# Moving the semaphore waits of attention score matmuls four TensorE instructions earlier

## The chip, the cores and the metric

The kernel runs as one program on the 8 cores of one Trainium2 chip, each core on its own data: a core takes one half of the sequence of one of four batch entries. The metric is the device time of the slowest core in microseconds. In every core five engines work on their own instruction streams and wait for each other by semaphores: TensorE (PE, matmuls into PSUM; its weight loads are shown apart as PEld), ScalarE (ACT, activations such as the exponential), VectorE (DVE), GpSimd (POOL) and SyncE (SP); the last two issue the DMAs here.

## The reference

The reference is a decoder layer: a sparse attention with three branches beside a short gated convolution, merged by gates and added to the input. What matters here is the attention with selected key blocks and the attention in a window, for 16 heads in 4 groups, 128 queries at a time:

```python
# branch 1, per group and block of queries: all key tiles up to the diagonal, blocks not selected masked
s = jnp.einsum('bqghd,bgqnkd->bgqhnk', qc, kg) * SCALE
p = masked_softmax(s, mask)
o_sel = jnp.einsum('bgqhm,bgqmd->bqghd', p, vg)
# branch 2: the last 5 key tiles (a window of 512)
s = jnp.einsum('bnqghd,bnkgd->bnghqk', qb, k_band) * SCALE
p = masked_softmax(s, mask)
o_win = jnp.einsum('bnghqk,bnkgd->bnqghd', p, v_band)
o_attn = gb[:, :, 0] * o_cmp + gb[:, :, 1] * o_sel + gb[:, :, 2] * o_win
```

## The kernel before

A core first norms and transposes its input, projects keys and values, then queries, does the attention, and then the gates, the convolution, the merge and the output projection. Barriers between the engines stand before and after the attention, so its length goes into the whole as it is.

The program is written out in Python in the order of issue. `Prog.op` appends an instruction to the list of its engine and works out from the tiles that it reads and writes which other engines' instructions it must wait for; a wait that an engine has already made is left out. `Prog.emit` then writes each engine's list, each instruction's waits right before it. So an engine's order is that of the Python code, and an engine that waits does not go on to what stands behind. `mm` (line 327 is its matmul; all matmuls but the first transposes have this line) is the helper for TensorE.

The attention runs over 32 units: 4 groups of heads times 8 blocks of 128 queries. A unit has 9 to 16 items of branch 1 (one for each key tile of 128 keys) and 5 items of branch 2, that is 14 to 21 items, each count in 4 units. An item has three parts, made by `branch_items`:

- `S(b)`: the score matmuls into PSUM bank `b`, all four heads at once (512 columns). Branch 1 has two, keys times queries and the mask of selected blocks, and a third one for the diagonal tile. Branch 2 has one, and a second for the first and the last tile.
- `E(b, p)`: one exponential on ScalarE (line 630) from bank `b` to the buffer `pT[p]`.
- `PV(p)`: four matmuls of 129 columns, one for each head, from `pT[p]` and the values into the banks 2 and 3 (branch 1) or 4 and 5 (branch 2).

Scores have two banks, used in turn, and `pT` has three buffers. The loop at the end of `attention` issues S and E of items 0 and 1, and then, for item i, S and E of item i+2 and PV of item i. S of item i+2 writes the bank that E of item i reads, so its first matmul waits for that E on ScalarE. PV of item i needs the same E, so that the wait before S(i+2) covers it. After item 3 the deferred transposition of the unit before is issued (`o_transpose`: four matmuls into a score bank and a copy on ScalarE, line 677). A unit begins and ends with small matmuls for the selection mask (`selb_transpose`, line 597 on ScalarE) and for the compressed branch (`cmp_pv`).

Of the kernel before, what the change touches and what calls it, by code (L numbers as in the profile page):

```python
# [13 lines left out]
S = 2048  # L14
# [36 lines left out]
class Prog:  # L51
# [16 lines left out]

    def op(self, eng, fn, reads=(), writes=(), dma_slot=None, ndma=1):
        waits = {}  # L70
# [18 lines left out]
        for src, v in waits.items():  # L89
            ck[src] = max(ck.get(src, 0), v)  # L90
            if isinstance(src, str):
                pc = self.ops[src][v - 1]["clock"]
                for s2, v2 in pc.items():
                    if s2 != eng:
                        ck[s2] = max(ck.get(s2, 0), v2)
        lst.append(dict(fn=fn, waits=waits, tok=tok, clock=dict(ck), dma_slot=dma_slot, ndma=ndma))
        for k in reads:
# [28 lines left out]
    def emit(self, final_wait_slots=()):  # L126
# [11 lines left out]
        with contextlib.ExitStack() as st:  # L138
# [5 lines left out]

            def run(e, engobj):
                for i, r in enumerate(self.ops[e]):
                    for src, v in r["waits"].items():
                        if isinstance(src, str):
                            engobj.wait_ge(esem[src], rank[(src, v)])  # L149
                        else:  # L150
                            engobj.wait_ge(dsem[src[1]], 16 * v)
                    if r["fn"] is None:
                        assert (e, i + 1) not in rank
                        continue
                    ins = r["fn"](engobj)
                    if r["dma_slot"] is not None:
                        insl = ins if isinstance(ins, (list, tuple)) else [ins]
                        assert len(insl) == r["ndma"]
                        for x in insl:
                            x.then_inc(dsem[r["dma_slot"]], 16)  # L160
                        assert (e, i + 1) not in rank
                    elif (e, i + 1) in rank:
                        ins.then_inc(esem[e], 1)
# [25 lines left out]
def build_program(dbg=None):  # L189
# [17 lines left out]
    with contextlib.ExitStack() as st:  # L207
# [31 lines left out]
        op = pg.op  # L239
# [85 lines left out]

        def mm(out, lhsT, rhs, start, stop, reads, writes):
            op("pe", lambda e: e.matmul(out, lhsT=lhsT, rhs=rhs, start=start, stop=stop, skip_group_check=True),  # L327
               reads=reads, writes=writes)

# [184 lines left out]
        def attention(_):  # L514
# [85 lines left out]
            def branch_items(u, br):  # L600
# [6 lines left out]
                for ki, kt in enumerate(kts):  # L607
                    def S(b, g=g, qt=qt, kt=kt, br=br, ql=ql, par=par):
                        ps = psb[b][:, 0:512].rearrange("p (h q) -> p h q", h=4)
                        rq = qT[:, 4 * g:4 * g + 4, qt * 128:(qt + 1) * 128]  # L610
                        qk = [("qT", 4 * g + h) for h in range(4)]
                        if br == 1:
                            diag = kt == ql
                            mm(ps, kTb[:, g, kt * 128:(kt + 1) * 128], rq, True, False, [("kTb", g)] + qk, [("ps", b)])
                            mm(ps, Emat[:, kt, :], selbT[:, par, :].unsqueeze(1).to_broadcast([128, 4, 128]),
# [4 lines left out]
                        else:  # L620
                            lo = kt == ql
                            hi = kt == ql - 4
                            mm(ps, kwT[:, g, (kt - 4) * 128:(kt - 3) * 128], rq, True, not (lo or hi),
                               [("kwT", g)] + qk, [("ps", b)])
                            if lo or hi:
# [60 lines left out]
            for u in range(32):  # L686
# [16 lines left out]
                for j in range(min(2, len(its))):  # L703
                    its[j][0][0](slots[j][0])
                    its[j][0][1](slots[j][0], slots[j][1])
                for i, (it, fin) in enumerate(its):
                    if i + 2 < len(its):
                        its[i + 2][0][0](slots[i + 2][0])
                        its[i + 2][0][1](slots[i + 2][0], slots[i + 2][1])
                    it[2](slots[i][1])  # L710
                    if fin is not None:
                        fin()
                    if i == 3 and deferred:
                        deferred.pop()()
                if deferred:
                    deferred.pop()()
# [306 lines left out]
```

## Time and profile before

| | |
|---|---|
| time, median of 2 runs | 2567.15 us (2446.18 and 2688.12) |
| profiled execution, its own time | 2446.96 us |
| its span on the slowest core (core 5) | 2445.2 us (all cores: 2436.9 to 2445.2) |
| TensorE busy | 2175.5 us, 89% |
| ScalarE busy | 709.7 us, 29% |
| VectorE busy | 571.8 us, 23% |

The page of the profile has a line for each engine with its busy time, its share of the span and its count of instructions, and lines that cut the span into 40 slices and give the busy share in tenths. A view by windows gives the same for chosen stretches, with the granted clock of TensorE (1.00 is 2.4 GHz, 0.50 is 1.2 GHz). A view by groups gives mean durations and the idle time of the engine before an instruction. A timeline gives instructions in order of time; equal ones in a row are merged (x4: four of them, with the time from the first's start to the last's end). Matmuls overlap in it: the next one starts before the one before has ended.

### The profile page before, as it was taken

The page shows a single profiled execution, that of the slowest core. Times are in us where ns is not written, and L with a number is a line of the kernel's source. Part 1 is how long each engine was busy: PE and PEld are TensorE (multiplying, and loading weights), DVE is VectorE, ACT ScalarE, POOL GpSimd, SP SyncE. Part 2 cuts the span into 40 slices and gives each one's busy share as a digit, 9 for nine tenths or more (in the row PEclk, how much of TensorE's full clock was granted, in tenths as well). Part 3 has the DMA queues.
Part 4 walks back from the last instruction along what each step waited for, and adds up shares of the span by engine and source line. Part 5 has one row for each costly group of instructions (what it writes and reads, how often), then busy time and mean ns, then how long its engine had stood idle before and what let it go on. Part 6 is the DMA issues. An engine that isn't in the chain of part 4 may idle for free.

```text
span 2445.2 us, 34615 instructions; the slowest of 8 cores (2436.9 to 2445.2 us)
## 1 busy us (share of the span) xinstructions
PE 2175.5 (89%) x13200; PEld 1160.6 (47%) x13200; DVE 571.8 (23%) x1619; ACT 709.7 (29%) x1155; POOL 188.9 (8%) x217
## 2 busy tenths in 40 slices
PE   2499999998978888888889999999999999999593
PEld 1345454784434444444444444444444444444483
DVE  3400000120034343434311233332221111111124
ACT  5710101001167777777742101111111110000003
POOL 0000000001100000000001111111111111111010
PEclk9995959999999999999999999999999999999797
DMA  9333333425600000000026556556655656666754
GB/s 214 131 35 35 35 35 35 44 30 70 86 1 1 1 2 1 1 1 1 1 35 85 71 70 82 74 69 79 77 69 70 84 72 77 78 74 82 189 73 152
DMA packets 224177, 148.22 MB, mean 61 GB/s; under 512 B 6160, under 2 KB 219408, under 8 KB 219792
## 3 DMA queue, kind: packets, MB, share of 16 engines
q0 software_dynamic: 218832, 110.30, 37.3%
q1 hardware_dynamic: 5184, 35.70, 4.2%
q8 instruction: 109, 1.79, 0.3%
q14 instruction: 52, 0.43, 0.1%
HBM read 247.89 MB, written 8.39 MB: 105 GB/s over the span
## 4 chain that ended last, share of the span: by engine, by line
PE 83%; ACT 8%; issue 4%; DMA 4%; DVE 1%; ACTq 0%; SPq 0%; POOL 0%; DVEq 0%; POOLq 0%
PE psum L327 83%; ACT sb_pT L630 3%; DMA sb_pan<-w_o 2%; DMA sb_R<-xctx 2%; ACT sb_hnT L377 1%; ACT sb_R L353 1%; ACT sb_hnT L677 1%; ACT sb_KV L883 1%; ACT sb_expT L528 0%; DMA sb_pan<-w_in 0%; ACT sb_selbT L597 0%; ACTq L149 0%; DVE sb_R L361 0%; DVE sb_hnT L907 0%; DVE sb_hnT L891 0%
## 5 line engine op out<-in xcount | busy, mean ns | idle before, releaser
L327 PE MATMUL psum<-sb_hnT,sb_pan 128*128 128x512 bf16 x5568 | 1220.8, 381 | 12.2 <-DMA sb_pan<-w_in 9.3
L327 PEld LDWEIGHTS psum<-sb_hnT,sb_pan 128*128 128x128 bf16 x5568 | 544.7, 98 | 670.1 <-issue 28.4
L630 ACT ACTIVATE sb_pT<-psum,sb_cA 128x512 bf16<-128x512 f32 x560 | 375.4, 687 | 99.5 <-PE psum L327 97.1
L327 PE MATMUL psum<-sb_R,sb_KV 128*128 128x512 bf16 x560 | 212.0, 379 | 54.5 <-ACT sb_pT L630 18.9
L327 PEld LDWEIGHTS psum<-sb_KV,sb_pT 128*128 128x128 bf16 x2240 | 167.8, 97 | 128.3 <-issue 21.0
L327 PE MATMUL psum<-sb_KV,sb_pT 128*128 128x129 bf16 x2240 | 214.7, 220 | 15.6 <-ACT sb_pT L630 15.6
L302 POOL DMA_DIRECT2D sb_pan<-w_in x77 | 67.4, 875 | 1650.0 <-PE psum L327 1038.8
L327 PE MATMUL psum<-sb_selbT,sb_cB 128*128 128x512 bf16 x400 | 151.8, 379 | 0.3 <-ACT sb_selbT L597 0.3
L842 ACT ACTIVATE sb_KV<-psum,sb_cA 128x512 f32<-128x512 f32 x64 | 44.0, 687 | 366.4 <-PE psum L327 366.4
L327 PE MATMUL psum<-sb_pan,sb_KV 128*128 128x256 bf16 x1024 | 114.8, 276 | 29.0 <-DMA sb_pan<-w_o 27.1
L854 DVE TENSOR_TENSOR sb_KV<-psum,sb_KV 128x512 f32<-128x512 f32 x64 | 44.3, 692 | 376.0 <-PE psum L327 376.0
L327 PE MATMUL psum<-sb_KV,sb_pan 128*128 128x127 bf16 x512 | 121.4, 407 | 2.2 <-ACT sb_KV L409 2.2
L327 PEld LDWEIGHTS psum<-sb_pan,sb_KV 128*128 128x128 bf16 x1024 | 101.5, 99 | 42.6 <-issue 29.8
L820 ACT ACTIVATE sb_KV<-psum,sb_cA 128x512 f32<-128x512 f32 x32 | 22.0, 687 | 318.8 <-PE psum L327 318.8
L327 PE MATMUL psum<-sb_R,sb_pan 128*128 128x512 bf16 x512 | 111.8, 379 | 0.0
L327 PEld LDWEIGHTS psum<-sb_R,sb_KV 128*128 128x128 bf16 x560 | 53.9, 96 | 114.1 <-issue 110.3
L372 PE MATMUL psum<-sb_cB,sb_R 128*128 128x128 bf16 x256 | 29.8, 309 | 81.2 <-DVE sb_R L361 65.6
L327 PE MATMUL psum<-sb_pan,sb_hnT 128*128 128x256 bf16 (+1 forms) x1024 | 101.2, 261 | 0.0
L327 PEld LDWEIGHTS psum<-sb_pan,sb_hnT 128*128 128x128 bf16 x1024 | 91.0, 98 | 10.4
L409 ACT ACTIVATE sb_KV<-psum,sb_cA 128x512 bf16<-128x512 f32 x60 | 41.2, 687 | 172.1 <-PE psum L327 172.1
L647 DVE TENSOR_SCALAR sb_sm<-psum 128x2 f32<-128x2 f32 x128 | 17.7, 159 | 261.7 <-PE psum L327 261.7
L327 PEld LDWEIGHTS psum<-sb_R,sb_pan 128*128 128x128 bf16 x512 | 50.2, 98 | 60.3
(108 smaller groups left out, 1225.2 us busy)
## 6 DMA issues: line engine op xcount, KB each, us to landing
sb_pan<-w_in POOLq DMA_DIRECT2D x152, 512.0 KB, 8.8
sb_R<-xctx SPq DMA_DIRECT2D x16, 1024.0 KB, 6.3
sb_pan<-p_attn POOLq DMA_DIRECT2D x16, 512.0 KB, 9.0
sb_pan<-p_conv POOLq DMA_DIRECT2D x16, 512.0 KB, 8.9
sb_pan<-w_o POOLq DMA_DIRECT2D x16, 512.0 KB, 7.5
sb_hnT<-xctx SPq DMA_DIRECT2D x8, 1024.0 KB, 21.7
out<-sb_hnT SPq DMA_DIRECT2D x8, 1024.0 KB, 3.9
sb_pan<-w1k POOLq DMA_DIRECT2D x4, 512.0 KB, 10.2
```

The costliest lines, as they stand in the source:

```text
L302: op("pool", lambda e: [e.dma_start(out=pan[s][:, 0:8, 0:ncols], in_=v[:, 0:8, :]), e.dma_start(out=pan[s][:, 8:16, 0:ncols], in_=v[:, 8:1 ...
L327: op("pe", lambda e: e.matmul(out, lhsT=lhsT, rhs=rhs, start=start, stop=stop, skip_group_check=True), reads=reads, writes=writes)
L353: op("act", lambda e, tt=tt, x_=x_: e.activation(out=sq, in_=x_, func=AF.Square, accum_out=stat[:, tt:tt + 1]), reads=[("xb", tt % 2)], wr ...
L372: op("pe", lambda e, pv=pv, k8=k8, kc=kc, xn_=xn_: e.transpose(out=pv[:, k8 * 128:(k8 + 1) * 128], in_=xn_[:, kc * 128:(kc + 1) * 128], id ...
L377: op("act", lambda e, pv=pv, k8=k8, tt=tt: e.activation(out=hnT[:, k8, tt * 128:(tt + 1) * 128], in_=pv[:, k8 * 128:(k8 + 1) * 128], func= ...
L409: op("act", lambda e: e.activation(out=dst[:, t, t0 - tshift:t0 - tshift + n], in_=ps, func=AF.Identity, bias=bias_col(seg, t)), reads=[(" ...
L630: op("act", lambda e: e.activation(out=pT[p][:], in_=psb[b][:, 0:512], func=AF.Exp, bias=cA[:, CA_KV + kt:CA_KV + kt + 1], scale=SCALE), r ...
L677: op("act", lambda e: e.activation(out=oT[:, 4 * g:4 * g + 4, qt * 128:(qt + 1) * 128], in_=psb[b][:, 0:512].rearrange("p (h q) -> p h q", ...
L820: op("act", lambda e: e.activation(out=zs[zi], in_=ps, func=AF.Silu, bias=bias_col("zc", c)), reads=[("ps", b), "cA"], writes=[("zs", zi)])
L842: op("act", lambda e: e.activation(out=gbuf[:, ct, ci, :], in_=ps, func=AF.Sigmoid, bias=bias_col(seg, j)), reads=[("ps", b), "cA"], write ...
L854: op("dve", lambda e: e.tensor_tensor(out=gbuf[:, ct, ci, :], in0=ps, in1=gbuf[:, ct, ci, :], op=ALU.mult), reads=[("ps", b), (seg, ct, ci ...
L883: op("act", lambda e, qt=qt: e.activation(out=wk[:, 0:2048], in_=resid[:, qt, :], func=AF.Square, accum_out=stat[:, 48 + qt:49 + qt]), rea ...
```

## The change

`op` and `mm` get an argument `hoist`. In `emit`, the waits of an instruction with `hoist=4` are not written before it but before the instruction that stands four places earlier in the same engine's list, ahead of that one's own waits. Only the first score matmul of an item uses it, and only from the loop at the end of `attention`, for items from 3 on (i of at least 1), except right after a transposition. The four instructions before such a score matmul are the four PV matmuls of item i-1. Which instructions run, and in what order, stays the same on every engine.

```diff
@@ emit
             def run(e, engobj):
+                pre = {}
                 for i, r in enumerate(self.ops[e]):
-                    for src, v in r["waits"].items():
+                    h = r.get("hoist", 0)
+                    if h and r["waits"]:
+                        pre.setdefault(max(0, i - h), []).append(r["waits"])
+                for i, r in enumerate(self.ops[e]):
+                    wl = list(pre.get(i, []))
+                    if not r.get("hoist", 0):
+                        wl.append(r["waits"])
+                    merged = {}
+                    for w in wl:
+                        for src, v in w.items():
+                            merged[src] = max(merged.get(src, 0), v)
+                    for src, v in merged.items():
                         if isinstance(src, str):
                             engobj.wait_ge(esem[src], rank[(src, v)])
@@ branch_items
-                    def S(b, g=g, qt=qt, kt=kt, br=br, ql=ql, par=par):
+                    def S(b, hoist=0, g=g, qt=qt, kt=kt, br=br, ql=ql, par=par):
...
-                            mm(ps, kTb[:, g, kt * 128:(kt + 1) * 128], rq, True, False, [("kTb", g)] + qk, [("ps", b)])
+                            mm(ps, kTb[:, g, kt * 128:(kt + 1) * 128], rq, True, False, [("kTb", g)] + qk, [("ps", b)], hoist=hoist)
...
-                               [("kwT", g)] + qk, [("ps", b)])
+                               [("kwT", g)] + qk, [("ps", b)], hoist=hoist)
@@ attention
+                broke = False
                 for i, (it, fin) in enumerate(its):
                     if i + 2 < len(its):
-                        its[i + 2][0][0](slots[i + 2][0])
+                        its[i + 2][0][0](slots[i + 2][0], hoist=(4 if (i >= 1 and not broke) else 0))
                         its[i + 2][0][1](slots[i + 2][0], slots[i + 2][1])
+                    broke = False
                     it[2](slots[i][1])
                     if fin is not None:
                         fin()
                     if i == 3 and deferred:
                         deferred.pop()()
+                        broke = True
```

On TensorE, at the start of unit 1, this stands before the change: S(2), PV(0), S(3), PV(1), S(4). `sb_R,sb_KV` are queries and keys (the first score matmul), `sb_selbT,sb_cB` the mask, `sb_KV,sb_pT` the values and the exponentials' output (PV); `s_act` is a wait for ScalarE, `s_dve` one for VectorE.

```order
L327 MATMUL psum<-sb_R,sb_KV 128x512 [waits s_act]
L327 MATMUL psum<-sb_selbT,sb_cB 128x512
L327 MATMUL psum<-sb_KV,sb_pT 128x129 [waits s_dve]
L327 MATMUL psum<-sb_KV,sb_pT 128x129
L327 MATMUL psum<-sb_KV,sb_pT 128x129 [waits s_dve]
L327 MATMUL psum<-sb_KV,sb_pT 128x129
L327 MATMUL psum<-sb_R,sb_KV 128x512 [waits s_act]
L327 MATMUL psum<-sb_selbT,sb_cB 128x512
L327 MATMUL psum<-sb_KV,sb_pT 128x129 x4
L327 MATMUL psum<-sb_R,sb_KV 128x512 [waits s_act]
```

S(2), S(3) and S(4) each wait for ScalarE, and PV(1) waits for nothing. At the same place on TensorE stands now:

```order
L339 MATMUL psum<-sb_R,sb_KV 128x512 [waits s_act]
L339 MATMUL psum<-sb_selbT,sb_cB 128x512
L339 MATMUL psum<-sb_KV,sb_pT 128x129 [waits s_act,s_dve]
L339 MATMUL psum<-sb_KV,sb_pT 128x129
L339 MATMUL psum<-sb_KV,sb_pT 128x129 [waits s_dve]
L339 MATMUL psum<-sb_KV,sb_pT 128x129
L339 MATMUL psum<-sb_R,sb_KV 128x512
L339 MATMUL psum<-sb_selbT,sb_cB 128x512
L339 MATMUL psum<-sb_KV,sb_pT 128x129 [waits s_act]
L339 MATMUL psum<-sb_KV,sb_pT 128x129 x3
L339 MATMUL psum<-sb_R,sb_KV 128x512
```

The waits of S(3) and S(4) have gone to the first matmul of PV(0) and of PV(1); on PV(0) it stands ahead of a wait for VectorE that was there already. S(2) keeps its wait. Further on in unit 1, around the transposition (`sb_cB,sb_obf`), TensorE has before: S(5), PV(3), the transposition, S(6), PV(4), S(7).

```order
L327 MATMUL psum<-sb_R,sb_KV 128x512 [waits s_act]
L327 MATMUL psum<-sb_selbT,sb_cB 128x512
L327 MATMUL psum<-sb_KV,sb_pT 128x129 x4
L327 MATMUL psum<-sb_cB,sb_obf 128x128 [waits s_dve,s_act]
L327 MATMUL psum<-sb_cB,sb_obf 128x128 [waits s_dve] x3
L327 MATMUL psum<-sb_R,sb_KV 128x512
L327 MATMUL psum<-sb_selbT,sb_cB 128x512
L327 MATMUL psum<-sb_KV,sb_pT 128x129 x4
L327 MATMUL psum<-sb_R,sb_KV 128x512 [waits s_act]
```

S(7) waits here for the transposition's copy on ScalarE. After the change the same stretch on TensorE is:

```order
L339 MATMUL psum<-sb_R,sb_KV 128x512
L339 MATMUL psum<-sb_selbT,sb_cB 128x512
L339 MATMUL psum<-sb_KV,sb_pT 128x129 x4
L339 MATMUL psum<-sb_cB,sb_obf 128x128 [waits s_dve,s_act]
L339 MATMUL psum<-sb_cB,sb_obf 128x128 [waits s_dve] x3
L339 MATMUL psum<-sb_R,sb_KV 128x512
L339 MATMUL psum<-sb_selbT,sb_cB 128x512
L339 MATMUL psum<-sb_KV,sb_pT 128x129 [waits s_act]
L339 MATMUL psum<-sb_KV,sb_pT 128x129 x3
L339 MATMUL psum<-sb_R,sb_KV 128x512
```

The transposition keeps its waits, PV(3) has none, and the wait of S(7) stands before PV(4).

## Rows read from the trace of the kernel before

**Rows 1.** The page: span, TensorE's busy time, and TensorE in 40 slices.
```profile
span 2445.2 us, 34615 instructions; the slowest of 8 cores (2436.9 to 2445.2 us)
...
PE 2175.5 (89%) x13200; PEld 1160.6 (47%) x13200; DVE 571.8 (23%) x1619; ACT 709.7 (29%) x1155; POOL 188.9 (8%) x217
...
PE   2499999998978888888889999999999999999593
```

**Rows 2.** By windows: from and to, length, busy us (instructions), clock, DMA share, GB/s.
```profile
core 5: us, PE busy (x) PEld busy (x) DVE busy (x) ACT busy (x) POOL busy (x), PEclk, DMA share, GB/s
695.00:1240.00 545.00, 450.08 (x3555) 253.58 (x3553) 220.17 (x1042) 408.07 (x635) 0.00 (x0) 1.00 0.01 1
```

**Rows 3.** Groups of 695 to 1240: busy us, mean ns | idle before, releaser.
```profile
L630 ACT ACTIVATE sb_pT<-psum,sb_cA 128x512 bf16<-128x512 f32 x549 | 368.0, 687 | 96.8 <-PE psum L327 94.6 <-ACT sb_pT L630 1.0
L327 PE MATMUL psum<-sb_KV,sb_pT 128*128 128x129 bf16 x2196 | 210.5, 220 | 15.2 <-ACT sb_pT L630 15.2
L327 PE MATMUL psum<-sb_R,sb_KV 128*128 128x512 bf16 x549 | 207.2, 377 | 53.7 <-ACT sb_pT L630 18.6 <-ACT sb_hnT L677 15.4
```

**Rows 4.** Timeline of TensorE in unit 1: start us, us, instruction [idle before].
```profile
707.22 0.39 PE L327 MATMUL psum<-sb_KV,sb_pT 128*128 128x129 bf16 x4
707.50 0.38 PE L327 MATMUL psum<-sb_R,sb_KV 128*128 128x512 bf16 x1
707.72 0.38 PE L327 MATMUL psum<-sb_selbT,sb_cB 128*128 128x512 bf16 x1
707.93 0.39 PE L327 MATMUL psum<-sb_KV,sb_pT 128*128 128x129 bf16 x4
708.37 0.38 PE L327 MATMUL psum<-sb_R,sb_KV 128*128 128x512 bf16 x1
...
710.65 0.59 PE L327 MATMUL psum<-sb_cB,sb_obf 128*128 128x128 bf16 x4 [0.76 <-ACT sb_pT L630]
```

**Rows 5.** Timeline of ScalarE in unit 1.
```profile
705.96 1.40 ACT L630 ACTIVATE sb_pT<-psum,sb_cA 128x512 bf16<-128x512 f32 x2 [0.96 <-PE psum L327]
707.54 1.40 ACT L630 ACTIVATE sb_pT<-psum,sb_cA 128x512 bf16<-128x512 f32 x2 [0.18 <-PE psum L327]
709.11 1.40 ACT L630 ACTIVATE sb_pT<-psum,sb_cA 128x512 bf16<-128x512 f32 x2 [0.18 <-PE psum L327]
711.35 0.60 ACT L677 ACTIVATE sb_hnT<-psum 128x512 bf16<-128x512 f32 x1 [0.83 <-PE psum L327]
...
714.62 3.41 ACT L630 ACTIVATE sb_pT<-psum,sb_cA 128x512 bf16<-128x512 f32 x5 [0.45 <-PE psum L327]
```

**Rows 6.** Timeline of weight loads in unit 1, one that had waited.
```profile
708.34 0.10 PEld L327 LDWEIGHTS psum<-sb_R,sb_KV 128*128 128x128 bf16 x1 [0.20 <-issue]
```

**Rows 7.** Timeline of all engines at the end of unit 0.
```profile
703.35 0.69 ACT L630 ACTIVATE sb_pT<-psum,sb_cA 128x512 bf16<-128x512 f32 x1 [0.23 <-PE psum L327]
...
704.18 0.39 PE L327 MATMUL psum<-sb_KV,sb_pT 128*128 128x129 bf16 x4 [0.53 <-ACT sb_pT L630]
...
704.41 0.22 PE L327 MATMUL psum<-sb_cB,sb_selb 128*128 128x128 bf16 x1
```

**Rows 8.** Timeline of ScalarE around the transposition of unit 2 (16 items).
```profile
723.98 1.35 ACT L630 ACTIVATE sb_pT<-psum,sb_cA 128x512 bf16<-128x512 f32 x2 [0.23 <-PE psum L327]
725.52 0.60 ACT L677 ACTIVATE sb_hnT<-psum 128x512 bf16<-128x512 f32 x1 [0.19 <-PE psum L327]
```

**Rows 9.** Timeline of TensorE at the start of the attention, at a clock of 0.50.
```profile
690.72 0.26 PE L327 MATMUL psum<-sb_cB,sb_selb 128*128 128x128 bf16 x1 [5.45 <-DVE sb_selb L590]
...
692.01 0.63 PE L327 MATMUL psum<-sb_selbT,sb_cB 128*128 128x512 bf16 x1
692.44 0.63 PE L327 MATMUL psum<-sb_R,sb_KV 128*128 128x512 bf16 x1
...
694.38 0.64 PE L327 MATMUL psum<-sb_KV,sb_pT 128*128 128x129 bf16 x4
694.82 0.50 PE L327 MATMUL psum<-sb_R,sb_KV 128*128 128x512 bf16 x1
```

More of the change, by code:

```diff
@@ L67, in _need, with op @@
         waits[src] = max(waits.get(src, 0), idx)
-    def op(self, eng, fn, reads=(), writes=(), dma_slot=None, ndma=1):
+    def op(self, eng, fn, reads=(), writes=(), dma_slot=None, ndma=1, hoist=0):
         waits = {}
@@ L95, in op @@
                         ck[s2] = max(ck.get(s2, 0), v2)
-        lst.append(dict(fn=fn, waits=waits, tok=tok, clock=dict(ck), dma_slot=dma_slot, ndma=ndma))
+        lst.append(dict(fn=fn, waits=waits, tok=tok, clock=dict(ck), dma_slot=dma_slot, ndma=ndma, hoist=hoist))
         for k in reads:
@@ L324, in hn_keys, with mm @@
             return [("hn", t) for t in range(t0 // 128, (t0 + n + 127) // 128)]
-        def mm(out, lhsT, rhs, start, stop, reads, writes):
+        def mm(out, lhsT, rhs, start, stop, reads, writes, hoist=0):
             op("pe", lambda e: e.matmul(out, lhsT=lhsT, rhs=rhs, start=start, stop=stop, skip_group_check=True),
-               reads=reads, writes=writes)
+               reads=reads, writes=writes, hoist=hoist)
         def fm_tile(slot, coff, chunks, evac, src=None, src_keys=None, nb=8):
```

## The prediction

> **What bounds the kernel now.** I first read the page: 2445.2 us of span, TensorE (PE) busy 89% of it [rows 1]. The run of 8s among the 9s of the PE line in tenths is the attention, so I cut that stretch out with the view by windows: 545 us in which PE is busy 450 and ScalarE (ACT) 408, neither full, at a granted clock of 1.00 [rows 2]. All that the change touches runs there; the rest of the program keeps its instructions and its waits. Then I read the groups of that stretch: 549 exponentials of 687 ns, 2196 probability-times-value matmuls and 549 first score matmuls, and before the latter PE stands idle 53.7 us in all [rows 3]. Two engines that are each idle part of the time and wait for each other make a ring, and the timelines of PE [rows 4] and ACT [rows 5] in unit 1 show it. I call the items of a unit 0, 1, 2 ..., and write S for an item's score matmuls, E for its exponential, PV for its four value matmuls. S(i+2) takes the PSUM bank that E(i) has read, so there are two rings, even and odd items, interleaved.
>
> One turn of a ring: E(1), the second of the pair at 705.96, starts at 705.96 + 1.40 - 0.69 = 706.67 and ends at 707.36 [rows 5]. S(3) starts at 707.50, 0.14 later; its second matmul starts 0.22 later at 707.72 and takes 0.38 [rows 4]. E(3), the second of the pair at 707.54, starts at 708.25, 0.15 after that matmul's end at 708.10, and takes 0.69 [rows 5]. Sum 0.14 + 0.22 + 0.38 + 0.15 + 0.69 = 1.58 us for two items, and the pairs of exponentials do start 1.58 and 1.57 apart (705.96, 707.54, 709.11). For window items S is one matmul, and the ring is 1.58 - 0.22 = 1.36; the row of five exponentials in 3.41 us [rows 5] gives (3.41 - 0.69)/4 x 2 = 1.36. PV is in neither ring: PV(0) runs at 707.22 and PV(1) at 707.93, while PE would otherwise stand waiting for E [rows 4].
>
> **The change, part by part.** No matmul, load, exponential or DMA is added or removed. The wait of S(i+2) for E(i) is moved four PE instructions up, to the first matmul of PV(i-1). Hoisted are the items from 3 to the last, except item 6 where the deferred transposition stands before it: in units of 14 to 21 items, each four times, 433 of 560.
>
> What is queued behind the moved wait: PV(i-1), which could have run at once, and then S(i+2). Is E(i) over by the time PE reaches PV(i-1)? No. PV(0) runs at 707.22, and E(1) ends at 707.36; PV(1) runs at 707.93, and E(2), the first of the pair at 707.54, ends at 708.23 [rows 4, 5]. From an end of E to the matmul that waited for it are 0.14 (above; also 703.35 + 0.69 = 704.04 to 704.18 [rows 7]). So PV(0) will start at 707.50 instead of 707.22, and PV(1) at about 708.37 instead of 707.93, and S comes only behind it. PV is now inside the ring. Its price: in rows 7 the four value matmuls that had just waited run from 704.18, and the next matmul starts at 704.41; one such block takes 0.39 with 0.22 for the last, (0.39 - 0.22)/3 = 0.057 each. I take 0.225 for four. The turn becomes 1.58 + 0.225 = 1.80 us, for window items 1.36 + 0.225 = 1.585. PE's own work in a turn is 2 x (0.225 + 0.43) = 1.31, so nothing but the ring sets it; ACT's is 2 x 0.69 = 1.38.
>
> Weight loads: a score matmul that waited has its load 0.03 before it (708.34 to 708.37 [rows 6]), exposed. In the changed order that exposed load is PV's, and S's can run under PV; the 0.14 has it already, so I count no gain. From below, S could follow PV 0.03 sooner; from above, the load could be exposed twice, 0.03 later.
> The Trainium skill (TensorE: Matmul & The Clock Gate, section "Architectural detail: the array is 16× 32×32, not 1× 128×128") states that TensorE's queue can pull a weight load ahead of matmuls in flight. By that rule alone the change saves the exposed load at each hoisted item, 433 x 0.03 = 13 us by [rows 6], and the time would be 2434; it is an eighth of what the moved wait costs in a turn, and no row lets the one come without the other.
>
> Turns to count. Up to the transposition the odd ring has two lengthened turns (S(3), S(5)). With an odd number N of items, the transposition's matmuls wait for E(5) (710.65 against E(5)'s end, 709.11 + 1.40 = 710.51 [rows 4, 5]): both turns count. Its copy on ACT (711.35 to 711.95) then releases S(7), and from there S(7), S(9) ... are (N-7)/2 turns. N = 15, 17, 19, 21: 6 + 7 + 8 + 9 = 30 turns. With N even the transposition waits for the even ring, and the copy starts at 725.52, behind E(5), which starts at 723.98 + 1.35 - 0.69 = 724.64 [rows 8]. E(5) comes 2 x 0.225 = 0.45 later, at 725.09, and the copy cannot begin before it is nearly over, at some 725.78: 0.26 instead of 0.45. Then S(8), S(10) ... are (N-8)/2 turns. N = 14, 16, 18, 20: 3 + 4 + 5 + 6 = 18 turns. So per eight units 48 x 0.225 + 4 x 0.26 = 11.84 us, and for 32 units 47.4 us.
>
> A second term: PV(0) has a wait of its own, for VectorE, which before lay under the score matmuls. Now it stands behind the moved wait on the same matmul. The trace has no two such waits in a row after a stall here; the nearest row is the transposition at 710.65, whose four matmuls each wait and take 0.59 [rows 4], (0.59 - 0.22)/3 = 0.123 each against 0.057 for value matmuls: 0.07 for a wait at the least, 0.12 at the most. I take 0.10, since here nothing is between the two waits that could hide one. It delays S(3) and with it E(5), in 31 units: 3.1 us. (Unit 0 has no earlier unit to wait for.)
>
> Sum: 47.4 + 3.1 = 50.5 us, all in the attention stage. The profiled execution took 2446.96 us, so 2497.5, rounded 2498, +2.1%. The median of the two runs shown, 2567.15, lies between one run like the profiled one (2446.18) and one 10% longer; the forecast stands for runs like the former.
>
> Bounds of the sum: low, S 0.03 sooner in 192 turns (-5.8) and 0.07 for the second wait (-0.9): 2491. High, S 0.03 later (+5.8), even units at the full 0.45 (16 x 0.19 = +3.0), 0.12 twice, since the third matmul of PV(0) waits for VectorE too (+4.3): 2511.
>
> **The rivals.**
> A, on the other side: PV loses nothing and S's load is hidden. It needs E(i) over 0.14 before PE reaches PV(i-1), that is 0.28 and 0.44 sooner than rows 4 and 5 have it; from that point on, the moved wait costs nothing. Then the idle time before score matmuls shrinks: 53.7 us [rows 3] x 433/560 = 41.5, so 2405 us; if all of it went, 2393. Against it: both pairs in the rows miss that point. The idle time there is E being late, which no place of the wait mends.
> B, nothing moves: ACT sets the pace and absorbs the later scores. For it: the window items run at 1.36 a pair against ACT's own 1.38. Against it: a lengthened turn is 1.585 or 1.80, above what ACT needs. Time 2447.
> C, PE's longer idling costs the clock as well. PE would be idle 1.80 - 1.31 = 0.49 us a turn instead of 0.27. At 1.2 GHz, as after the 5.45 us idle before 690.72, score matmuls start 0.43 apart and take 0.63, and four value matmuls 0.44 [rows 9]: a turn would be 0.14 + 0.44 + 0.43 + 0.63 + 0.15 + 0.69 = 2.48, 0.68 more, on some 250 turns 170 us: 2668. Against it: with PE idle 95 us of the 545, the granted clock is 1.00 throughout [rows 2].
> The Trainium skill (same page, section "A second HAM failure mode: psum-queue depth-cycling") tells of a kernel whose short idles between groups of matmuls, while it cycled through PSUM banks, made the clock swing between its two levels. By that rule C would come true; the trace of before, which has such idles all through the stage, does not agree with it, and no row shows the longer ones.
>
> **How the numbers follow.** The lengthened ring has 0.88, A 0.04, B 0.04, C 0.04. The predicted time is that of the ring, 2498; its own bounds, 2491 to 2511, hold nearly all of the 0.88. I let the range reach to 2488, because the slowest core stands up to 8 us above others [rows 1] and may change. It leaves out A, B, C and a little of the ring, under 2 in 10. Two per cent, about what a measurement of this kernel can tell from no change, is 2496 and lies just below the forecast: of the ring's 0.88 I put 0.56 above it and 0.32 below. Slower by over 2%: 0.56 + 0.04 (C) = 0.60. Within 2%: 0.32 + 0.04 (B) + 0.02 (A at 2405) = 0.38. Faster by over 2%: 0.02 (A at 2393).
>
> **What would show it.** Right: in unit 1 the pairs of exponentials 1.80 apart instead of 1.58; value matmuls starting 0.14 after an exponential's end, with the next score matmul 0.22 behind them; the idle time moved from before the score matmuls to before the value matmuls; exponentials still 687 ns; clock 1.00; the stage longer by some 50 us and all others as before. Wrong: value matmuls that start without a wait (A, B), matmuls of 0.63 inside the stage (C), or pairs still 1.58 apart. The step most open is the count of turns around the transposition and PV(0)'s second wait; they decide on which side of 2% the time comes out.

## The result, and the profile after

The changed kernel took 2517.68 us (median of 11 runs, 2492.67 to 2787.18), the kernel before, run in turn with it, 2446.87 us (median of 10). Without the runs of either kernel that took over 1.5% more than its fastest one the ratio is 1.0233, 95% interval 1.0193 to 1.0272. The forecast was 2498 us with a range of 2488 to 2511, and the median lies 7 us above that range.

In six of the changed kernel's 11 runs two or four of the eight cores took 20 to 40 us more at a lower mean granted clock (0.939 to 0.948 against 0.956 to 0.959). No run of before beside them is longer by so much: eight took 2445.46 to 2447.38 us, two 2688 and 2693. The five runs without it took 2492.67, 2493.89, 2494.97, 2495.06 and 2495.43 us, 46 to 49 us more than before. So there are two things to explain: some 48 us, and some 22 more.

The profiled execution, 2514.66 us, has both. Its spans by core, with the mean granted clock of TensorE:

```profile
core 2: 2513.0 us, clock 0.947
core 3: 2508.5 us, clock 0.947
core 5: 2492.5 us, clock 0.958
```

Cores 2 and 3 are 15 to 27 us longer than the other six, which lie between 2486.4 and 2493.0. Core 5 shows the change alone (2445.2 us before [rows 1], so +47.3), core 2 the rest. The page, whose 40 slices are 63 us long and come from core 2, shows where the rest lies:

```profile
PE   2599999989977777777779999999999999999594
...
PEclk9986869998889999999999999999999999999797
```

TensorE's slices of the attention have become a run of 7s, where [rows 1] had 8s. The three 8s in a row of the clock line begin in the slice from 565 us on, in the query projection, and reach into the first of the 7s. The projection's groups between 570 and 690 us, of core 2 and then of core 5 (busy us, mean ns | idle before):

```profile
L339 PE MATMUL psum<-sb_hnT,sb_pan 128*128 128x512 bf16 x459 | 120.7, 436 | 0.0
```
```profile
L339 PE MATMUL psum<-sb_hnT,sb_pan 128*128 128x512 bf16 x488 | 105.5, 379 | 0.0
```

The same matmul without any wait takes 436 ns instead of 379. The windows of core 2 (from and to, length, busy us and instructions of each engine, granted clock, DMA share, GB/s) show the lower clock beginning at about 569 us and over at about 730, when the attention has begun:

```profile
core 2: us, PE busy (x) PEld busy (x) DVE busy (x) ACT busy (x) POOL busy (x), PEclk, DMA share, GB/s
564.00:569.00 5.00, 5.00 (x24) 2.20 (x23) 0.00 (x0) 0.69 (x1) 0.00 (x0) 0.97 1.19 140
569.00:580.00 11.00, 11.00 (x44) 4.56 (x42) 0.00 (x0) 2.06 (x3) 1.04 (x2) 0.81 0.24 33
...
716.00:730.00 14.00, 11.83 (x81) 5.44 (x79) 5.28 (x27) 9.26 (x15) 0.00 (x0) 0.82 0.01 2
730.00:760.00 30.00, 23.12 (x188) 12.16 (x189) 11.73 (x55) 20.85 (x32) 0.00 (x0) 1.00 0.01 1
```

A clock of 0.81 lies between the two levels of 1.2 and 2.4 GHz. TensorE was 100% busy when it fell, and no instruction that the change touches had run by then.

Now the attention, on core 5. The window that answers to [rows 2] is 592 us long for the same 549 exponentials, against 545 (columns as above):

```profile
695.00:1287.00 592.00, 457.03 (x3545) 229.11 (x3545) 219.30 (x1039) 408.30 (x635) 0.00 (x0) 1.00 0.00 1
```

Its groups, which answer to [rows 3] (busy us, mean ns | idle before, releaser):

```profile
L642 ACT ACTIVATE sb_pT<-psum,sb_cA 128x512 bf16<-128x512 f32 x549 | 370.0, 687 | 146.2 <-PE psum L339 143.8 <-ACT sb_pT L642 0.8
L339 PE MATMUL psum<-sb_KV,sb_pT 128*128 128x129 bf16 x2189 | 209.9, 219 | 80.4 <-ACT sb_pT L642 63.3 <-ACT sb_hnT L689 6.5 <-issue 0.4
L339 PE MATMUL psum<-sb_R,sb_KV 128*128 128x512 bf16 x547 | 207.1, 379 | 29.9 <-ACT sb_pT L642 16.9 <-ACT sb_hnT L689 13.0
```

The work has the same durations. TensorE's idle time before score matmuls fell from 53.7 to 29.9 us, and before value matmuls it rose from 15.2 to 80.4: the net, +41.4 us, is most of the loss, and ScalarE's idle time before exponentials rose with it, from 96.8 to 146.2. The timeline of TensorE in unit 1 (start us, us, instruction [idle before]) answers to [rows 4]:

```profile
707.62 0.40 PE L339 MATMUL psum<-sb_KV,sb_pT 128*128 128x129 bf16 x4 [0.22 <-ACT sb_pT L642]
707.86 0.38 PE L339 MATMUL psum<-sb_R,sb_KV 128*128 128x512 bf16 x1
708.08 0.38 PE L339 MATMUL psum<-sb_selbT,sb_cB 128*128 128x512 bf16 x1
708.39 0.39 PE L339 MATMUL psum<-sb_KV,sb_pT 128*128 128x129 bf16 x4
708.61 0.38 PE L339 MATMUL psum<-sb_R,sb_KV 128*128 128x512 bf16 x1
708.83 0.38 PE L339 MATMUL psum<-sb_selbT,sb_cB 128*128 128x512 bf16 x1
```

And ScalarE, which answers to [rows 5]:

```profile
705.98 1.40 ACT L642 ACTIVATE sb_pT<-psum,sb_cA 128x512 bf16<-128x512 f32 x2 [0.96 <-PE psum L339]
707.55 0.69 ACT L642 ACTIVATE sb_pT<-psum,sb_cA 128x512 bf16<-128x512 f32 x1 [0.18 <-PE psum L339]
708.61 1.44 ACT L642 ACTIVATE sb_pT<-psum,sb_cA 128x512 bf16<-128x512 f32 x2 [0.36 <-PE psum L339]
710.41 0.69 ACT L642 ACTIVATE sb_pT<-psum,sb_cA 128x512 bf16<-128x512 f32 x1 [0.37 <-PE psum L339]
```

E(2) ends at 707.55 + 0.69 = 708.24. PV(1) starts at 708.39, 0.15 later, S(4) 0.22 behind it, S(4)'s second matmul at 708.83, and E(4), the second of the pair at 708.61, at 708.61 + 1.44 - 0.69 = 709.36. From E(2) to E(4) are 1.81 us; from E(3) at 708.61 to E(5) at 710.41 are 1.80. Before it was 1.58. The first turn is longer: E(1) ends at 707.38, PV(0) starts only at 707.62, and from E(1) at 706.69 to E(3) are 1.92. The stage's own length is read from the selection copy (the copy of the selection mask on ScalarE, one in each unit), by its first and last start in the 32 units:

```profile
L609 ACT ACTIVATE sb_selbT<-psum x32: 277/278/278, 689.9 to 1273.9; 128x128 bf16<-128x128 f32 x32
```

That is 584.0 us for 31 units; the same copy on core 5 of before went from 691.1 to 1228.6, 537.5 us. So 31 units lost 46.5 us.

### The profile page after: what moved, and what is told of

It is laid out like the page before. It is cut to its first block, busy times and chain, and to the rows that moved or that the text cites. A ratio compares the mean times of both kernels' runs of the same rounds, so it can differ in the third digit from the quotient of the medians.

```text
span 2513.0 us, 34615 instructions; the slowest of 8 cores (2486.4 to 2513.0 us)
## 1 busy us (share of the span) xinstructions
PE 2205.7 (88%) x13200; PEld 1140.9 (45%) x13200; DVE 571.8 (23%) x1619; ACT 710.8 (28%) x1155; POOL 189.0 (8%) x217
## 4 chain that ended last, share of the span: by engine, by line
PE 79%; ACT 11%; issue 5%; DMA 3%; DVE 1%; ACTq 0%; SPq 0%; POOL 0%; DVEq 0%; POOLq 0%
PE psum L339 79%; ACT sb_pT L642 7%; DMA sb_pan<-w_o 2%; DMA sb_R<-xctx 1%; ACT sb_hnT L389 1%; ACT sb_R L365 1%; ACT sb_hnT L689 1%; ACT sb_KV L898 1%; ACTq L161 0%; DMA sb_pan<-w_in 0%; ACT sb_expT L540 0%; ACT sb_selbT L609 0%; DVE sb_obf L676 0%; DVE sb_R L373 0%; DVE sb_hnT L922 0%
## 5 line engine op out<-in xcount | busy, mean ns | idle before, releaser
L339 PE MATMUL psum<-sb_hnT,sb_pan 128*128 128x512 bf16 x5568 | 1240.1, 386 | 11.6 <-DMA sb_pan<-w_in 8.7
L339 PEld LDWEIGHTS psum<-sb_KV,sb_pT 128*128 128x128 bf16 x2240 | 144.1, 97 | 267.5 <-issue 241.0
L384 PE MATMUL psum<-sb_cB,sb_R 128*128 128x128 bf16 x256 | 29.8, 309 | 80.4 <-DVE sb_R L373 64.6
```

The costliest lines, as they stand in the source:

```text
L384: op("pe", lambda e, pv=pv, k8=k8, kc=kc, xn_=xn_: e.transpose(out=pv[:, k8 * 128:(k8 + 1) * 128], in_=xn_[:, kc * 128:(kc + 1) * 128], id ...
```

## The experiments

The theory to test is the lengthened ring: what stands behind the moved wait, four value matmuls, is paid once in every turn, and PV(0)'s second wait once a unit. It has two rivals inside the attention: that part of the loss is a lower clock, and that the moved wait costs something of its own wherever it stands. On the lower clock of the projection there are two accounts. In one it is the change's doing, and the expectations name two forms of it. C1: a lower clock begins in the projection of any of these kernels, and ends early at the thinner start of the changed attention (TensorE busy 457 of 592 us against 450 of 545), so that it shows as a short stretch. C2: the short stretch goes with the changed attention, wherever in it the waits were moved. In the other account such a stretch comes and goes by itself, in either kernel.

**Both kernels again.** The kernel before, unchanged, and the changed kernel, unchanged.

> The kernel before, unchanged. If the stretch of lowered clock (granted 0.81 on two cores from 569 us on, ahead of the attention) comes by itself, some of these runs have pairs of cores about 20 to 25 us longer than the others, at a granted clock of 0.947 instead of 0.957 (about 2470 us instead of 2446). If it comes with the change, no run here has it, and all that are not wholly slowed lie within 2445 to 2448 us.

> The changed kernel, unchanged. Undisturbed cores 2484 to 2494 us (clock 0.957), so that an undisturbed run takes 2492 to 2496. If the lowered clock comes with the change, about half of the runs again have a pair of cores at 0.947 and 2508 to 2520 us; if it comes by itself, its share is that of the kernel before in the same hours.

Before again: median 2446.99 us, ratio 0.9997 (0.9987 to 1.0007). The changed kernel: 2495.32, 2496.09, 2495.36 and 2496.31 us, ratio 1.0199 (1.0184 to 1.0214), with no core at a lower clock. So the change alone costs 2.0%, and the 22 us are not in every set of runs. Between the accounts of the lower clock these runs don't decide: neither kernel had the stretch.

**How many value matmuls stand behind the wait.** Two instead of four:

```diff
-its[i + 2][0][0](slots[i + 2][0], hoist=(4 if (i >= 1 and not broke) else 0))
+its[i + 2][0][0](slots[i + 2][0], hoist=(2 if (i >= 1 and not broke) else 0))
```

> The wait is moved up two TensorE instructions instead of four, to the third value matmul. Theory (the value matmuls behind the wait lie in the ring from an exponential's end to the next exponential of its bank): 2 x 0.056 = 0.11 us a turn instead of 0.225, half of the 47 us: 2469 to 2472 us on undisturbed cores, pairs of exponentials 1.69 apart in unit 1 (1.58 before, 1.80 with four). Rival (what costs is that the wait moved at all, by its own handling on TensorE, and not what stands behind it): as much as with four, 2490 to 2494. Second rival (cost only once the wait stands ahead of the first value matmul, since that one's weight load is what it holds up): near 2447.

Measured: 2469.58, 2471.70 and 2472.02 us (a fourth run 2672.92), ratio 1.0101 (1.0081 to 1.0122): +24 us, half of the change's loss for half of the matmuls, and neither rival's time. ScalarE in unit 1 of this kernel:

```profile
707.37 0.69 ACT L642 ACTIVATE sb_pT<-psum,sb_cA 128x512 bf16<-128x512 f32 x1 [0.18 <-PE psum L339]
708.30 1.45 ACT L642 ACTIVATE sb_pT<-psum,sb_cA 128x512 bf16<-128x512 f32 x2 [0.24 <-PE psum L339]
709.99 0.69 ACT L642 ACTIVATE sb_pT<-psum,sb_cA 128x512 bf16<-128x512 f32 x1 [0.24 <-PE psum L339]
```

E(2) starts at 707.37, E(4) at 708.30 + 1.45 - 0.69 = 709.06; E(3) at 708.30, E(5) at 709.99. Both turns are 1.69 us, half-way between 1.58 and 1.80.

**The second wait.** The changed kernel, but an instruction's own waits are written ahead of those moved to it, so that PV(0)'s wait for VectorE is over before the stall begins:

```diff
-                    wl = list(pre.get(i, []))
+                    wl = []
                     if not r.get("hoist", 0):
                         wl.append(r["waits"])
+                    wl += pre.get(i, [])
```

> As the changed kernel, but where the moved wait meets a wait that the instruction already had (the first value matmul of a unit, for VectorE), the instruction's own wait is written first and can pass while the exponential still runs. Theory (a second wait behind a stalled one costs 0.1 us in 31 units): 3 us less than the changed kernel, 2489 to 2491 on undisturbed cores, and in unit 1 the first value matmul 0.14 after the exponential's end instead of 0.25. Rival (the second wait is absorbed later in the unit, at the transposition): the same 2492 to 2494 although that matmul starts sooner.

Measured: 2492.45 and 2494.05 us, in the rival's range and not in the theory's, and two runs of 2516.68 and 2522.79 us with two and four cores at 0.944 to 0.951; with all four the ratio is 1.0243 (1.0185 to 1.0301), which can't tell 3 us. The first two are some 2.5 us below the changed kernel beside them. Without the disturbance the trace is sharper: PV(0) in unit 1, the exponentials ahead of it, and the selection copies of this kernel:

```profile
707.64 0.40 PE L340 MATMUL psum<-sb_KV,sb_pT 128*128 128x129 bf16 x4
```
```profile
706.10 1.40 ACT L643 ACTIVATE sb_pT<-psum,sb_cA 128x512 bf16<-128x512 f32 x2 [0.96 <-PE psum L340]
```
```profile
L610 ACT ACTIVATE sb_selbT<-psum x32: 277/278/278, 689.6 to 1272.5; 128x128 bf16<-128x128 f32 x32
```

From E(1)'s end, 706.10 + 1.40 = 707.50, to PV(0) are 0.14 instead of 0.24, so the second wait's price is 0.10. But 31 units take 582.9 us against 584.0, 1.1 less and not 3. Unit by unit, from copy to copy, the 15 of them with an odd number of items are 0.09 shorter than in the changed kernel on the mean (14 of them by 0.04 to 0.20), and the 16 with an even number are 0.01 longer (from 0.15 shorter to 0.41 longer). Unit 6, with 20 items, shows where the delay goes in an even unit. E(5), the copy of the transposition and the transposition's matmuls, first in the changed kernel and then here:

```profile
800.07 0.69 ACT L642 ACTIVATE sb_pT<-psum,sb_cA 128x512 bf16<-128x512 f32 x1 [0.23 <-PE psum L339]
800.67 0.60 ACT L689 ACTIVATE sb_hnT<-psum 128x512 bf16<-128x512 f32 x1
...
799.98 0.59 PE L339 MATMUL psum<-sb_cB,sb_obf 128*128 128x128 bf16 x4
```
```profile
799.09 1.50 ACT L643 ACTIVATE sb_pT<-psum,sb_cA 128x512 bf16<-128x512 f32 x2 [0.30 <-PE psum L340]
800.62 0.60 ACT L690 ACTIVATE sb_hnT<-psum 128x512 bf16<-128x512 f32 x1
...
799.92 0.59 PE L340 MATMUL psum<-sb_cB,sb_obf 128*128 128x128 bf16 x4
```

The unit's selection copy starts at 794.53 and at 794.48. E(5) follows it by 5.54 us in the changed kernel and by 5.42 here (799.09 + 1.50 - 0.69 = 799.90), but the transposition's copy follows it by 6.14 in both, 0.10 and 0.11 after the transposition's matmuls have ended. These wait for the even ring, which PV(0)'s second wait does not touch. In 10 of the 15 even units after unit 0 the copy stands at 6.14 or 6.15, in either kernel. So the rival (absorbed at the transposition) is right for most even units, and the theory for odd ones.

**Six places.** The wait goes ahead of two more instructions, the score matmuls of the item before (`hoist=6`).

> The wait is moved up six instructions: for items with two score matmuls it then stands ahead of the scores of the item before, S(i+1), too. Theory (what stands behind the moved wait enters the ring): S(i+1) can start only when E(i) is over, so each exponential follows the one before by 0.14 + 0.22 + 0.38 + 0.15 + 0.69 = 1.58 us instead of two in 1.58; in unit 1 the exponentials stand 1.5 to 1.6 apart, and with 433 hoisted items (160 of them in the window, 0.68 each, the others 0.79 each) the time is some 300 us longer, 2700 to 2780. Rival (a fixed cost for each moved wait): 2492 to 2496 as with four.

Measured: 2840.82 us (profiled) and 2924.18, more than expected. Windows of the stage on core 5 (all of it, and ten microseconds with the clock at its lower level), two exponentials of unit 2 at full clock with a score matmul beside them, and a score matmul at the lower clock:

```profile
695.00:1600.00 905.00, 573.43 (x3482) 297.40 (x3482) 220.65 (x1036) 406.37 (x621) 0.00 (x0) 0.82 0.00 1
778.00:788.00 10.00, 7.67 (x32) 3.36 (x31) 0.00 (x0) 3.44 (x5) 0.00 (x0) 0.50 0.00 1
```
```profile
754.41 0.69 ACT L642 ACTIVATE sb_pT<-psum,sb_cA 128x512 bf16<-128x512 f32 x1 [0.89 <-PE psum L339]
755.99 0.69 ACT L642 ACTIVATE sb_pT<-psum,sb_cA 128x512 bf16<-128x512 f32 x1 [0.89 <-PE psum L339]
```
```profile
755.25 0.38 PE L339 MATMUL psum<-sb_R,sb_KV 128*128 128x512 bf16 x1 [0.76 <-ACT sb_pT L642]
```
```profile
709.33 0.63 PE L339 MATMUL psum<-sb_R,sb_KV 128*128 128x512 bf16 x1
```

The order became serial, as expected: one exponential, not two, in 1.58 us, because the two rings have been made into one. On top the clock fell to 1.2 GHz in parts of the stage (0.82 on the mean), and score matmuls take 0.63 there; the expected 300 us had no term for that, and how much of the time above it is the clock's was not taken apart. This is what the prediction's rival C described, in a kernel whose TensorE stands 0.76 us idle before a score matmul and is busy 573 of 905 us; the changed kernel, with 0.22 idle before value matmuls and busy 457 of 592, stays at 1.00. That the idle time is what lowers the clock is argued from the two stages side by side, not tested by itself. The Trainium skill (TensorE: Matmul & The Clock Gate, section "A second HAM failure mode: psum-queue depth-cycling") tells of such swings between the two levels when short idles stand between groups of matmuls; the traces here have them with the idles of 0.76 and not with those of 0.22.

**What makes it wait, taken away.** The kernel before, nothing hoisted, but the scores get a third bank: bank 6, which the compressed branch uses at the start of a unit, serves scores from item 4 on, and the transposition goes to bank 7.

```diff
-                b = sbank[0] % 2
-                sbank[0] += 1
+                b = 7
@@ attention
-                    slots.append((sbank[0] % 2, pbuf[0] % 3))
-                    sbank[0] += 1
+                    slots.append((i % 2 if i < 4 else (6, 0, 1)[(i - 4) % 3], pbuf[0] % 3))
```

> The kernel before, nothing hoisted; from item 4 of each unit on the scores use three PSUM banks in turn (bank 6, which the compressed branch has left by then, beside 0 and 1), and the transposition uses bank 7. S(i+2) then needs E(i-1), not E(i). Theory (the ring of two banks sets the pace): the ring is gone from item 4 on, the exponentials stand 0.66 to 0.70 apart (ScalarE sets the pace) instead of 0.79, and the stop of some 1 us at the transposition shrinks to the 0.5 to 0.6 of its copy: 1 to 1.5 us a unit, 2400 to 2415 us. Rival (TensorE's own exposed weight loads and waits set the pace): 2440 to 2447.

Measured: 2375.43 to 2376.41 us in four runs of five (the fifth 2606.40), ratio 0.9705 (0.9692 to 0.9719): 72 us faster than before, more than expected. The stage on core 5 takes 469.0 us from the first to the last selection copy (685.2 to 1154.2), against 537.5, at a granted clock of 1.00. Exponentials of one unit, and the transposition:

```profile
704.23 1.85 ACT L630 ACTIVATE sb_pT<-psum,sb_cA 128x512 bf16<-128x512 f32 x3
706.25 3.73 ACT L630 ACTIVATE sb_pT<-psum,sb_cA 128x512 bf16<-128x512 f32 x6 [0.17 <-PE psum L327]
```
```profile
703.08 0.39 PE L327 MATMUL psum<-sb_cB,sb_obf 128*128 128x128 bf16 x4
```

The transposition, with 0.76 us of idle time before it in [rows 4], runs without a stop. Three exponentials of branch 1 take 1.85 us, (1.85 - 0.69)/2 = 0.58 apart, where the ring held two items to 1.58. The six at the end of the unit, of which five are window items, take 3.73, (3.73 - 0.69)/5 = 0.61 apart, against 0.68 for window items before. So the two-bank ring, with the transposition in it, had held the stage, as the prediction read it. The run has two changes, the scores' third bank and the transposition's own; what each won was not measured apart.

**The same wait where there is no ring.** The three banks and the hoist of four together.

> The three banks of the other kernel and the waits moved up four as in the changed kernel. Theory (a moved wait costs only while the exponential is not over when its new place is reached): from item 5 on the moved wait is for E(i-1), for which the value matmuls there wait anyway, so it costs nothing; only S(3) and S(4) of each unit still pay, at most 0.3 us a unit: 0 to 10 us above the three banks alone. Rival (the moved wait itself costs, or gains by weight loads that are hidden): 30 us or more above, or 5 us or more below.

Measured: 2382.76 to 2386.01 us, ratio 0.9739 (0.9726 to 0.9753), 8.1 us above the three banks alone (medians 2383.82 and, of the four runs, 2375.69). Value matmuls at the start of a unit and exponentials further on:

```profile
702.61 0.40 PE L339 MATMUL psum<-sb_KV,sb_pT 128*128 128x129 bf16 x4 [0.22 <-ACT sb_pT L642]
...
703.83 0.39 PE L339 MATMUL psum<-sb_KV,sb_pT 128*128 128x129 bf16 x4 [0.40 <-DVE sb_impw L581]
```
```profile
708.55 3.73 ACT L642 ACTIVATE sb_pT<-psum,sb_cA 128x512 bf16<-128x512 f32 x6 [0.17 <-PE psum L339]
```

The six later exponentials take the same 3.73 us: there the moved wait is for an exponential that has long ended, and it costs nothing. It costs at the start of a unit, where PV(0) and PV(1) now wait for what only S(3) and S(4) need: S(3) the exponential E(1), S(4) VectorE, which has still to read bank 6. So no price of the moved wait by itself shows; it costs where it makes work wait that was ready.

**Some units only.** The hoist in the first 8 units, and in the last 24:

```diff
-its[i + 2][0][0](slots[i + 2][0], hoist=(4 if (i >= 1 and not broke) else 0))
+its[i + 2][0][0](slots[i + 2][0], hoist=(4 if (i >= 1 and not broke and u < 8) else 0))
```
```diff
-its[i + 2][0][0](slots[i + 2][0], hoist=(4 if (i >= 1 and not broke) else 0))
+its[i + 2][0][0](slots[i + 2][0], hoist=(4 if (i >= 1 and not broke and u >= 8) else 0))
```

> The changed kernel with the wait moved only in units 0 to 7, the first of the four groups of heads. Ring theory: a quarter of the cost, 12 us: 2457 to 2460 on undisturbed cores. On the clock of 0.81: it begins ahead of the attention, where all kernels are alike. Theory C1 (it begins in any of these kernels; TensorE's idling at the start of the attention ends it in the changed kernel, while the denser attention of the kernel before keeps it on for most of the program): with a thin first group, runs with a lowered clock are mostly 20 to 40 us longer (mean clock of a core 0.94 to 0.95), few or none 100 us or more (0.92 and below). Theory C2 (the short stretch belongs to the changed attention as a whole): lowered runs are as in the kernel before, 80 to 250 us longer.

> The changed kernel with the wait moved only in units 8 to 31. Ring theory: three quarters of the cost, 35 us: 2481 to 2484 on undisturbed cores, with units 0 to 7 as in the kernel before. On the clock of 0.81 ahead of the attention: theory C1 (the thin start of the attention cuts a lowered stretch short): here the start is dense, so no runs that are only 20 to 40 us longer; lowered runs are 70 us longer or more, as in the kernel before. Theory C2 (the short stretch goes with the changed attention, wherever in it the waits were moved): runs at 2500 to 2525 in some four of ten.

Measured: first 8 units 2460.13 to 2461.39 us in five runs of six (the sixth 2688.85), ratio 1.0053 (1.0039 to 1.0067), +13 us; last 24 units 2481.47, 2481.68 and 2482.71 us, some 36 above the runs of before at 2445 to 2447.5 beside them, 2505.49 and 2504.18 us with cores at a mean clock of 0.946 and 0.947, and 2571.40; ratio without the last 1.0144 (1.0079 to 1.021). 13 + 36 = 49 is the whole change's loss: the price adds up over units. On the clock: in the last-24 kernel, whose attention begins like that of before, cores 0, 1, 6 and 7 of the profiled execution are long (2499.1 to 2503.7 us, the other four 2470.2 to 2480.1). Windows of core 0, in the projection, at the start of the attention and further on in it:

```profile
570.00:690.00 120.00, 119.20 (x449) 49.72 (x457) 0.00 (x0) 19.92 (x29) 12.22 (x14) 0.81 0.54 65
716.00:728.00 12.00, 10.79 (x80) 6.02 (x78) 4.83 (x24) 8.48 (x14) 0.00 (x0) 0.81 0.01 1
731.00:760.00 29.00, 23.42 (x190) 13.31 (x188) 12.67 (x62) 21.01 (x34) 0.00 (x0) 1.00 0.01 1
```

The same 0.81 in the same place, and over at the same time: on the two cores of the changed kernel's profile that have it and on the four here it begins at about 569 us and is last granted at 729 to 731. Here the first unit with a moved wait starts at 852.6. So the thin attention did not end it, and two runs of 2504 and 2505 us are what C1 had ruled out; C2's forecast, some four runs of ten, they meet. The first-8 kernel, whose attention begins thin, showed no short stretch in its six runs.

**The changed kernel a third time.**

> The changed kernel once more, for the share of its runs in which two or four cores lose 20 to 40 us at a mean clock of 0.94 to 0.95. Undisturbed cores 2484 to 2495 us again. Theory C2 and C1: some four of ten runs at 2508 to 2535, few at 2570 or more. Rival (the first comparison had a bad hour): none in these runs, and long ones at the rate of the kernel before.

Measured: five of six runs 2494.62 to 2496.51 us, one 2517.54 with cores 2 and 3 at 0.946 and 0.947; ratio 1.018 (1.012 to 1.024). The kernel before, beside it and the last-24 kernel, now has such runs too: 2467.53, 2468.72, 2468.74 and 2468.88 us with one pair of neighbouring cores at 0.944 to 0.946, against 2445 to 2447.5 without, +22 us each. So the stretch does not need the change, and C2 is out as well. Its share moved from set to set (they ran on different chips at different hours): in the changed kernel 7 of 12 executions, then 0 of 4, then 1 of 6; in before none in the earlier sets and 4 of 11 in the last. In the first set and in that of the own wait first (2 of 4), though, the runs of before beside them, 10 and 27 executions, showed none.

## Why the prediction was right or wrong

**The ring: right.** The terms 0.14, 0.22 and 0.15 came out as 0.15, 0.22 and 0.15, a turn as 1.80 and 1.81 us for 1.80, and half the matmuls gave half the loss. The count of turns was the step called most open. With the second wait out of the way, from selection copy to selection copy, units of 15, 17, 19 and 21 items lost 1.29 to 1.41, 1.54 to 1.61, 1.57 to 1.80 and 1.95 to 2.00 us, for 6 to 9 turns by 0.225 = 1.35, 1.58, 1.80 and 2.03; units of 14, 16, 18 and 20 lost 1.03 to 1.07 (unit 0, which has no transposition, 1.57), 1.11 to 1.15, 1.33 to 1.39 and 1.54 to 1.60, for 0.94, 1.16, 1.39 and 1.61. Over 31 units that is 582.9 - 537.5 = 45.4 us, and with the last unit's 2.0 it is the 47.4 of the sum. To the tenth that is partly luck: the 0.26 for even units was put down to the copy that waits for E(5), and it is the transposition's matmuls, behind the even ring's one lengthened turn, that set the copy there (5.91 to 5.98 us behind the selection copy before, 6.14 in most even units after). The weight load, which the bounds let come 0.03 sooner or later in every turn, did neither.

**PV(0)'s second wait: right price, wrong count.** 0.10 us was right, but "in 31 units: 3.1 us" was not: it shows in odd units, and in most even ones the transposition hides it. In the changed kernel 31 units lost 46.5 us and the last 2.1, so 48.6, of which 1.2 are the second wait. The sum of 50.5 was 1.9 too high. The span of core 5 grew by 47.3, since its attention began 1.2 us earlier (689.9 against 691.1).

**Rivals A and B: wrong.** Value matmuls wait, and ScalarE did not absorb the longer turn. C did not come true for this change (clock 1.00 in the attention of core 5); it did with six places.

**What failed: "the forecast stands for runs like the former".** The times shown had one run at 2446 and one 10% longer, and the prediction took it that runs are either. There is a third kind, in which a stretch at a granted clock of 0.81 makes some cores some 22 us longer, and on both pairs of a die up to 40; 7 of the changed kernel's 12 executions had it. The prediction had no term for it. The range was then made from the bounds of the ring alone, up to 2511; undisturbed runs lie in it, at its lower side (2492.67 to 2495.43, 2.6 to 5.3 us below 2498), and the median of all lies above it. Rival C looked for a lower clock inside the attention and as an effect of the change; it began ahead of the attention, and the kernel before has it too. No row of before shows such a stretch, so the term could not be worked out; but room for it in the range could have been left, since the times shown said that the time of this program depends on more than its instructions.

**The 2% line.** Without the disturbance the change costs 1.0199 (1.0184 to 1.0214): on the line, as the chances had it. The first comparison's 1.0233 has changed runs in it that carry the 22 us and runs of before that don't.

**What stays open.** What sets off the stretch at 0.81 from about 569 us on, what ends it at about 730, and why it comes on pairs of neighbouring cores. Also whether the change makes it more frequent: the kernel before has it without any moved wait, so the change isn't needed, but runs this few and this uneven from set to set don't exclude that it matters. Where in the execution the stretch lies is seen in the two profiles that have it; for the other runs it is inferred from the cores' mean clock and time.

## What to carry to other kernels

A wait on an engine that works in order belongs right before the first instruction that needs it: put earlier, it delays every ready instruction behind it unless what it waits for is already over, and if these stand in a ring of buffers, each turn pays their whole length, to be counted turn by turn from the timeline. Where the stall itself is the trouble, it goes by taking away what makes the instruction wait: here a third bank for the scores, with one of its own for the transposition, won 72 us, where each of the three earlier places of the wait that were tried lost time. And a range made from one trace has to leave room for what a single trace can't show, above all where the times shown already disagree.

## What the runs showed of the hardware

Two exponentials of 0.69 us each can start less than 0.69 apart: with three banks three of them stood 0.58 apart and six 0.61; [rows 8] had two already in 1.35, 0.66 apart. The prediction had put ScalarE's own pace at 0.69 an item. It is quicker, which is part of why 2375 us came where 2400 to 2415 were expected of the three banks; how large a part was not taken apart.

A granted clock of 0.81 came on pairs of neighbouring cores in a stretch that began with TensorE 100% busy, while the other cores, with the same instructions, stood at 0.94 to 0.97 over 564 to 700 us; a matmul of 512 columns took 436 ns in it instead of 379. The Trainium skill (TensorE: Matmul & The Clock Gate, section "Seeing it yourself") tells of a peak-current limit that takes a whole die to 13/16, which is 0.81; the value agrees with the rows, but in the profiled execution only cores 2 and 3 of their die had it, so that by the rows here it does not act on the die as one. And in the attention the granted clock stayed at 1.00 with idles of 0.22 us before groups of matmuls (TensorE busy 457 of 592 us), and went back and forth between 1.00 and 0.50 with idles of 0.76 (573 of 905, with the matmuls at the lower level counted at their longer times).
